# Eight-expert mixture layer: the last expert's tokens finished in slot order, the other rows combined and stored while that expert runs

**Profiler page.** One profiled execution on the slowest core, in us unless ns is written; L12 is line 12 of the kernel. 1 busy time (PEld: TensorE's weight loads), 2 busy tenths in 40 slices (PEclk: granted clock), 3 DMA queues, 4 the chain that ended last, 5 costly groups with the idle time before them and its releaser, 6 DMA issues.

```text
span 4091.5 us, 87398 instructions; the slowest of 8 cores (4053.7 to 4091.6 us)
## 1 busy us (share of the span) xinstructions
PE 3859.8 (94%) x31301; PEld 2318.6 (57%) x31301; DVE 1565.2 (38%) x3326; ACT 1846.0 (45%) x2699; POOL 881.8 (22%) x1001
## 2 busy tenths in 40 slices
PE   6999999999899999999999999959999999999994
PEld 2666555444444444666555444546767768677672
DVE  5566556422412214566656422531212112112134
ACT  4799999722412213899999622311111111111112
POOL 1112333333100001113333333321211121112201
PEclk9999999999999999999999999979999999999997
DMA  5001221131763341001121131749989989889987
GB/s 142 10 8 33 54 49 38 43 60 32 192 133 96 80 97 47 10 8 43 44 50 37 45 57 28 155 75 154 169 152 161 163 154 158 153 145 164 179 182 230
DMA packets 116508, 391.50 MB, mean 96 GB/s; under 512 B 19184, under 2 KB 30960, under 8 KB 97904
## 3 DMA queue, kind: packets, MB, share of 16 engines
q0 software_dynamic: 65008, 275.09, 38.7%
q1 hardware_dynamic: 51072, 110.65, 8.4%
HBM read 576.98 MB, written 49.61 MB: 153 GB/s over the span
## 4 chain that ended last, share of the span: by engine, by line
PE 82%; DMA 5%; issue 4%; DVE 4%; ACT 3%; POOL 1%; DVEq 0%; SPq 0%; another core or an unknown queue 0%; ACTq 0%; POOLq 0%
PE ps L2342 18%; PE ps L2367 10%; PE ps L1693 8%; PE ps L1884 7%; PE ps L876 6%; PE ps L852 5%; PE ps L1707 4%; PE ps L1906 4%; PE ps L928 3%; PE ps L853 2%; PE ps L932 1%; PE ps L1777 1%; PE ps L955 1%; PE ps L772 1%; ACT PT L1108 1%
## 5 line engine op out<-in xcount | busy, mean ns | idle before, releaser
L1108 ACT ACTIVATE PT<-ps 128x1024 bf16<-128x1024 f32 x1024 | 1024.2, 1035 | 102.1 <-PE ps L853 87.3
L2342 PE MATMUL ps<-xgT,wgu_t 128*128 128x256 bf16 (+1 forms) x7168 | 836.2, 280 | 14.1 <-DMA wgu_t<-wE 8.3
L2342 PEld LDWEIGHTS ps<-xgT,wgu_t 128*128 128x128 bf16 x7168 | 704.1, 98 | 146.3 <-issue 15.4
L2442 ACT ACTIVATE sge<-ps 128x304 f32<-128x304 f32 x448 | 166.4, 421 | 665.0 <-PE ps L2342 655.1
L2367 PE MATMUL ps<-wdn_t,aT 128*128 128x512 bf16 x2072 | 455.5, 379 | 3.4 <-DVE yst L2483 3.4
L2507 DVE TENSOR_TENSOR aT<-ps,sge 128x304 bf16<-128x304 f32 x448 | 191.8, 470 | 617.9 <-PE ps L2342 582.2
L1693 PE MATMUL ps<-hT,wm_t 128*128 128x512 bf16 x1536 | 366.2, 382 | 0.0
L2367 PEld LDWEIGHTS ps<-wdn_t,aT 128*128 128x128 bf16 x2072 | 200.8, 98 | 239.6 <-issue 7.1
L1884 PE MATMUL ps<-hT,wf_t 128*128 128x512 bf16 x1408 | 304.7, 379 | 0.0
L1719 ACT ACTIVATE sg<-ps,vec 128x512 bf16<-128x512 f32 x192 | 131.7, 687 | 355.8 <-PE ps L1693 353.9
L1693 PEld LDWEIGHTS ps<-hT,wm_t 128*128 128x128 bf16 x1536 | 151.1, 98 | 183.5 <-issue 3.9
(11 more groups left out here) (311 smaller groups left out, 6048.8 us busy)
## 6 DMA issues: line engine op xcount, KB each, us to landing
wgu_t<-wE POOLq DMA_DIRECT2D x112, 1024.0 KB
wdn_t<-wEd POOLq DMA_DIRECT2D x112, 512.0 KB
wf_t<-wF POOLq DMA_DIRECT2D x22, 1024.0 KB, 8.7
ropeAt<-ropeA SPq DMA_DIRECT2D x40, 512.0 KB, 4.2
wm_t<-wM POOLq DMA_DIRECT2D x48, 384.0 KB, 4.7
xrb<-x SPq DMA_DIRECT2D x19, 512.0 KB, 5.9
x<-xrb SPq DMA_DIRECT2D x16, 512.0 KB, 6.4
xrc<-x SPq DMA_DIRECT2D x16, 512.0 KB, 5.0
```

The source lines that it names most:

```text
L1108: e.activation(out=t.PT[sl % 3][:], in_=src, func=AF.Exp, scale=scale).then_inc(s.ex.h, 1)
L2342: ins = e.matmul(ps[banks[2 * v + i]][:, 0:b - a], wv[:, v, c, k, :], t.xgT[:, k, a:b], start=(k == 0), stop=(k == 7))
L2442: e.activation(out=t.sge[n % 3][:, 0:HALF], in_=ps[GU_BANKS[ch % 2][i]][:, 0:HALF], func=AF.Silu).then_inc(s.es.h, 1)
```

**Timings so far.**

| quantity | value |
|---|---|
| median of 3 runs | 4088.43 us (4088.18 to 4096.91) |
| the profiled execution, its time and the slowest core's span | 4093.16 us, 4091.6 us |
| spans of cores 0 to 7 | 4064.8, 4075.3, 4060.4, 4091.5, 4091.6, 4067.6, 4053.7, 4066.1 us |
| granted TensorE clock, mean of a core | 0.978 to 0.981 |
| TensorE matmuls busy | 3859.8 us, 94% of the span |
| VectorE, ScalarE busy | 1565.2 us, 1846.0 us |
| share of the chain that ended last | TensorE 82%, DMA 5%, issue 4%, VectorE 4%, ScalarE 3% |
| DMA and HBM | 391.50 MB in packets; HBM read 576.98 MB, written 49.61 MB |

**Reference program.**

```python
def rmsnorm(x, g):
    y = x * lax.rsqrt(jnp.mean(x * x, axis=-1, keepdims=True) + EPS)
    return y * g

def moe_ffn(h, w_router, w_e_gate, w_e_up, w_e_down):      # N_EXPERTS 8, TOP_K 2, D_FF_EXPERT 3584
    logits = jnp.einsum('btd,de->bte', h, w_router)
    top_v, top_i = lax.top_k(logits, TOP_K)
    top_w = jax.nn.softmax(top_v, axis=-1)
    gate = jnp.einsum('btk,btke->bte', top_w, jax.nn.one_hot(top_i, N_EXPERTS))
    out = jnp.zeros_like(h)
    for e in range(N_EXPERTS):
        out = out + gate[..., e:e + 1] * swiglu(h, w_e_gate[e], w_e_up[e], w_e_down[e])
    return out

# layer 1:
x = x + moe_ffn(rmsnorm(x, g_ffn[1]), ...)
return rmsnorm(x, g_final)
```

**Modification.** In the routing stage the residual is also stored to DRAM as `x3` (2048 rows of 4 KB). Early in layer 1 the 4096 token rows of each `yt` tensor are filled with copies of `x`, 16 DMAs of 1 MB, so that a row that has not been written holds finite numbers. Each slot's table entry gets a fourth word, the output row: the token, or for an unused slot a spare row behind the 2048 tokens (the output tensor grows by 608 rows, and the host drops them).

Expert 6 (the last but one) now carries the adding of all first rows, two per odd chunk from chunk 11 and 16 of them behind chunk 27 and its token copies; expert 7 carries all second rows in the same way. The last expert scatters nothing to `yt`. Its tokens' residual and their other expert's rows are gathered in slot order from `x3` and `yt` while its first half runs, the scaled PSUM tiles are added to them, and they are normed in slot order and scattered to the output. All 16 token tiles are normed and stored during that expert's down projection; the rows of its own tokens in them are overwritten by the last scatter, which waits for those stores. The squares of the norm run behind the chunks, with one Ln and one Exp for all 16 tiles.

The core of the diff (left out: the packing and table entries, the new tiles, the waits renumbered for them, and the larger output):

```diff
@@ -1609,6 +1613,10 @@
         elif kind == "lc" and a == (0, 0, 0) and l == 1:
             e.dma_start(out=t.tab[:], in_=dr["ropeB"][:, :]).then_inc(s.ropeB.h, 16)
+            for r in range(16):
+
+                half, at, src = r // 8, r % 8 * 512, r % 4 * 512
+                e.dma_start(out=dr[f"yt{half}"][at:at + 512, :], in_=dr["x"][src:src + 512, half * 512:half * 512 + 512]).then_inc(s.mt0.h, 16)
         elif kind == "n1" and a[1] == 0:
@@ -2238,6 +2249,10 @@
         e.wait_ge(s.cast.h, s.cast.at(tt))
         e.dma_start(out=dr["h3"][TT(tt), :], in_=t.hbr[tt % 3][:]).then_inc(s.h3[tt % 3].h, 16)
+        if tt >= 4:
+            for i in range((tt - 4) * 4 // 3, (tt - 3) * 4 // 3):
+                e.wait_ge(s.radd.h, s.radd.at(i, 1))
+                e.dma_start(out=dr["x3"][TT(i), :], in_=t.xres[:, i, :]).then_inc(s.xr[3].h, 16)
@@ -2270,6 +2285,19 @@
 DN_LEAVE = ((0, 1, 2, 3, 4), (3, 4, 0, 1, 2))
 DN_ACT = (1, 3)
+
+
+NQ = 3 * 4 * NT
+NLN = NQ + NT
+NZ = NLN + 2
+CZ = 4 * NT
+CGO = CZ + 2 * CAPT + 1
+CSUM = CGO + CAPT
+
+
+def rows_at(ch):
+
+    return range(ch - 11, min(32, ch - 9)) if ch < 27 else range(16, 32)
@@ -2430,7 +2458,12 @@
     token_copy(0, 1)
     token_copy(0, 3)
-    y = 0
+
+    def squares(tt):
+        e.wait_ge(s.comb.h, s.comb.at(32 + 2 * tt + 1))
+        if tt >= 2:
+            e.wait_ge(s.nrm.h, s.nrm.at(NQ + tt - 2))
+        e.activation(out=t.sq3[tt % 2][:], in_=t.xres[:, tt, :], func=AF.Square, accum_out=t.ssq[:, tt:tt + 1]).then_inc(s.nrm.h, 1)
     for ex in range(NEXP):
@@ -2440,9 +2473,12 @@
                     e.wait_ge(s.ea.h, s.ea.at(n - 3))
                 e.activation(out=t.sge[n % 3][:, 0:HALF], in_=ps[GU_BANKS[ch % 2][i]][:, 0:HALF], func=AF.Silu).then_inc(s.es.h, 1)
-        if ex + 1 < NEXP:
-            token_copy(ex + 1, 1)
-            token_copy(ex + 1, 3)
+            if ex == NEXP - 1 and ch % 2 and ch >= 13:
+                squares((ch - 13) // 2)
+        if ex == NEXP - 1:
+            break
+        token_copy(ex + 1, 1)
+        token_copy(ex + 1, 3)
         for half in range(2):
@@ -2453,9 +2489,31 @@
                     sc = t.mtab[ex % 2][0:w, col, 2:3].bitcast(F32)
                     e.activation(out=t.yst[pos][0:w, :], in_=ps[DN_BANKS[half][i]][0:w, :], func=AF.Copy, scale=sc).then_inc(s.eya.h, 1)
-    for tt in range(NT):
-        e.wait_ge(s.comb.h, s.comb.at(48 + tt))
-        norm_act(K, e, t.sq3[tt % 2], t.xres[:, tt, :], 4, tt)
+    for tt in range(8, NT):
+        squares(tt)
+
+    e.wait_ge(s.nrm.h, s.nrm.at(NQ + NT - 1))
+    e.activation(out=t.ssq[:], in_=t.ssq[:], func=AF.Ln, bias=t.epsb[:, 0:1], scale=1.0 / D).then_inc(s.nrm.h, 1)
+    e.wait_ge(s.nrm.h, s.nrm.at(NLN))
+    e.activation(out=t.ssq[:], in_=t.ssq[:], func=AF.Exp, scale=-0.5).then_inc(s.nrm.h, 1)
+
+    for half in range(2):
+        for k, i in enumerate(DN_LEAVE[half]):
+            w = tile_rows(i)
+            n = 5 * half + k
+            if n == 0:
+                e.wait_ge(s.comb.h, s.comb.at(CZ + 2 * CAPT))
+            e.wait_ge(*left(s, NEXP - 1, half, i))
+            e.wait_ge(s.nrm.h, s.nrm.at(NZ + n - 2))
+            e.activation(out=t.sq3[n % 2][0:w, 0:512], in_=t.zx[i][0:w, half * 512:half * 512 + 512], func=AF.Square, accum_out=t.zs[0:w, half, i:i + 1]).then_inc(s.nrm.h, 1)
+    e.wait_ge(s.comb.h, s.comb.at(CSUM))
+    e.activation(out=t.zs[:, 0, :], in_=t.zs[:, 0, :], func=AF.Ln, bias=t.epsb[:, 0:1], scale=1.0 / D).then_inc(s.nrm.h, 1)
+    e.wait_ge(s.nrm.h, s.nrm.at(NZ + 10))
+    e.activation(out=t.zs[:, 0, :], in_=t.zs[:, 0, :], func=AF.Exp, scale=-0.5).then_inc(s.nrm.h, 1)
+    e.wait_ge(s.nrm.h, s.nrm.at(NZ + 11))
+    for i in range(CAPT):
+        w = tile_rows(i)
+        e.activation(out=t.zx[i][0:w, 0:512], in_=t.zl[2 * i][0:w, :], func=AF.Copy, scale=t.zs[0:w, 0, i:i + 1]).then_inc(s.nrm.h, 1)
@@ -2482,18 +2540,35 @@
                 e.tensor_scalar(out=t.yst[pos][0:w, :], in0=ps[DN_BANKS[half][i]][0:w, :], scalar1=sc, scalar2=None, op0=ALU.mult).then_inc(s.eyd.h, 1)
-    def first_rows(n):
-        tt, half = n // 2, n % 2
-        e.wait_ge(s.yg[n % 4].h, s.yg[n % 4].at(n // 4))
+    def add_rows(n):
+
+        tt, half = n % 32 // 2, n % 2
+        if n == 0:
+            e.wait_ge(s.xr[3].h, x3_stored())
+        e.wait_ge(s.yg[n % 5].h, s.yg[n % 5].at(n // 5))
+        if n >= 32:
+            e.wait_ge(s.comb.h, s.comb.at(n - 32))
         x = t.xres[:, tt, half * 512:half * 512 + 512]
-        e.tensor_tensor(out=x, in0=t.ygt[n % 4][:], in1=x, op=ALU.add).then_inc(s.comb.h, 1)
-
-    def second_rows(n):
-        half, tt = n // 16, n % 16
-        e.wait_ge(s.yg[n % 8].h, tail_at(s, n))
-        e.wait_ge(s.comb.h, s.comb.at(2 * tt + half))
-        x = t.xres[:, tt, half * 512:half * 512 + 512]
-        e.tensor_tensor(out=x, in0=t.ytl[n % 20][:], in1=x, op=ALU.add).then_inc(s.comb.h, 1)
+        e.tensor_tensor(out=x, in0=t.ygt[n % 5][:], in1=x, op=ALU.add).then_inc(s.comb.h, 1)
+
+    def final(tt):
+        if tt == 0:
+            e.wait_ge(s.nrm.h, s.nrm.at(NLN + 1))
+            e.wait_ge(s.gain.h, s.gain.at(4))
+        x = t.xres[:, tt, :]
+        e.scalar_tensor_tensor(out=x, in0=x, scalar=t.ssq[:, tt:tt + 1], in1=t.gain3[:], op0=ALU.mult, op1=ALU.mult).then_inc(s.fin.h, 1)
+
+    def last_leave(half):
+
+        ex = NEXP - 1
+        for i in DN_LEAVE[half]:
+            w, col = tile_rows(i), tile_col(i)
+            e.wait_ge(s.ed.h, s.ed.at(ex * 14 + half * 7 + 6))
+            e.wait_ge(s.comb.h, s.comb.at(CZ + 2 * CAPT - 1))
+            sc = t.mtab[ex % 2][0:w, col, 2:3].bitcast(F32)
+            z = t.zx[i][0:w, half * 512:half * 512 + 512]
+            e.scalar_tensor_tensor(out=z, in0=ps[DN_BANKS[half][i]][0:w, :], scalar=sc, in1=z, op0=ALU.mult, op1=ALU.add).then_inc(left(s, ex, half, i)[0], 1)
+
     for i in (0, 2, 4):
@@ -2505,34 +2580,49 @@
                     e.wait_ge(s.eg.h, s.eg.at(2 * C + 1))
                 e.tensor_tensor(out=at_cols(t, ch, i * HALF, i * HALF + HALF), in0=ps[GU_BANKS[ch % 2][2 + i]][:, 0:HALF], in1=t.sge[n % 3][:, 0:HALF], op=ALU.mult).then_inc(s.ea.h, 1)
-            if ex == NEXP - 1 and ch % 2 and ch >= 5:
-                first_rows(ch - 5)
-                first_rows(ch - 4)
-        if ex + 1 < NEXP:
-            for i in (0, 2, 4):
-                token_copy(ex + 1, i)
-        else:
-            for n in range(24, 32):
-                first_rows(n)
+            if ex >= NEXP - 2 and ch % 2 and 11 <= ch < 27:
+                for n in rows_at(ch):
+                    add_rows(32 * (ex - NEXP + 2) + n)
+        if ex == NEXP - 1:
+            break
+        for i in (0, 2, 4):
+            token_copy(ex + 1, i)
+        if ex == NEXP - 2:
+            for n in rows_at(27):
+                add_rows(n)
         leave(ex, 0)
-        if ex == NEXP - 1:
-            for n in range(16):
-                second_rows(n)
         leave(ex, 1)
-    for tt in range(NT + 1):
-        if tt < NT:
-            second_rows(16 + tt)
-        if tt:
-            e.wait_ge(s.nrm.h, s.nrm.at(3 * (64 + tt - 1) + 2))
-            if tt == 1:
-                e.wait_ge(s.gain.h, s.gain.at(4))
-            x = t.xres[:, tt - 1, :]
-            e.scalar_tensor_tensor(out=x, in0=x, scalar=t.ssq[:, tt - 1:tt], in1=t.gain3[:], op0=ALU.mult, op1=ALU.mult).then_inc(s.fin.h, 1)
-
-
-def tail_at(s, n):
-
-    return s.yg[n % 8].at((8 if n % 8 < 4 else 0) + n // 8)
+    for n in rows_at(27):
+        add_rows(32 + n)
+    for tt in range(2):
+        final(tt)
+    e.wait_ge(s.xs.h, s.xs.at(CAPT * NEXP + 3 * CAPT - 1))
+    for i in range(CAPT):
+        w = tile_rows(i)
+        for half in range(2):
+            z = t.zx[i][0:w, half * 512:half * 512 + 512]
+            e.tensor_tensor(out=z, in0=t.zl[2 * i + half][0:w, :], in1=z, op=ALU.add).then_inc(s.comb.h, 1)
+    e.memset(t.zs[:], 1.0).then_inc(s.comb.h, 1)
+    last_leave(0)
+    for i in range(CAPT):
+        w = tile_rows(i)
+        e.wait_ge(*left(s, NEXP - 1, 0, i))
+        e.tensor_tensor(out=t.zl[2 * i][0:w, :], in0=t.zx[i][0:w, 0:512], in1=t.gain3[0:w, 0:512], op=ALU.mult).then_inc(s.comb.h, 1)
+    for tt in range(2, NT):
+        final(tt)
+    last_leave(1)
+    e.wait_ge(s.nrm.h, s.nrm.at(NZ + 9))
+    e.tensor_tensor(out=t.zs[:, 0, :], in0=t.zs[:, 0, :], in1=t.zs[:, 1, :], op=ALU.add).then_inc(s.comb.h, 1)
+    e.wait_ge(s.nrm.h, s.nrm.at(NZ + 11))
+    for i in range(CAPT):
+        w = tile_rows(i)
+        z = t.zx[i][0:w, 512:1024]
+        e.scalar_tensor_tensor(out=z, in0=z, scalar=t.zs[0:w, 0, i:i + 1], in1=t.gain3[0:w, 512:1024], op0=ALU.mult, op1=ALU.mult).then_inc(s.fin.h, 1)
+
+
+def x3_stored():
+
+    return (2 + 16 + NT) * 16
@@ -2554,6 +2644,26 @@
             e.indirect_dma_start(out=t.xs[0:w, i, :], out_offset=None, in_=dr["h3"],
                                  in_offset=bass.IndirectOffsetOnAxis(ap=t.mtab[ex % 2][0:w, tile_col(i), 0:1], axis=0)).then_inc(s.xs.h, 16)
+
+    def last_rows():
+
```

(98 more changed lines are left out.)

**After the run.** The kernel now needs 0.56% more time.

The changed kernel is slower: 4115.6 us median of 8 runs against 4093.02 us of the kernel before, ratio 1.0056 with a 95% interval of 1.0039 to 1.0073, so about 23 us. So taken, the changed kernel took 4103.4 to 4127.8 us, the kernel before 4079.8 to 4098.0. A core's span scatters by some 9 us from one execution of the changed kernel to the next, so a core mean over two or three executions is good to 2 or 3 us, an estimate.

A forecast was written before the change was run, and what follows sets the result against it. TensorE was taken to bound the kernel until the last expert's down projection ends, then a tail. 36 us off the tail less 16 (stalls 15, hidden traffic 1) gains 20 us: 4068 us, range 4054 to 4082.

The forecast's parts named there:

- The tail would shrink by 36 us, from 54 to about 18: Behind the last matmul: scatter to yt, reload and 16 norms leave; slot-tile work of about 18 us stays, 36 us less.
- Expert 6's 16 adds would hold TensorE for 9 us: After expert 6's last token copy: 16 VectorE adds at 1.1 us end near 3850; TensorE waits about 9 us.
- Expert 7's adds would hold it for 5 to 6 us: Behind expert 7's chunks: adds, squares, norms and gathered-row adds let the first tile leave near 4012, 5 to 6 us late.
- Fill and x3 stores hidden, 1 us: The stores and the traffic of x3 and of the fill were taken as hidden, costing 1 us.
- The strongest way to slower that the prediction named: Last down projection: crowded DMA engines, late weights, scatter waiting for 8 MB of stores; over 36 us back, 4100 us; slower 0.04.

**Why the prediction was wrong.**

It forecast 4068 us and 20 us gained; measured were 4115.6 us (median) and 23 us lost. Step by step:

- **The tail would shrink by 36 us, from 54 to about 18.** Right in mechanism and nearly in size: 56.3 to 21.8 us in the mean of the cores, 34.5 us. Adds of 0.68 us each, squares, one Ln and Exp, and scatters issued 1.3 us apart came as forecast; behind the last scatter's instruction the core took 7.4 us to end, where 3 to 5 were taken.
- **Expert 6's 16 adds would hold TensorE for 9 us.** Right in mechanism, too small: 14.8 us in the mean, up to 16.3. The prediction took 1.1 us per add from the old place of the adds; on core 4 the 16 now took from 3875.0 to 3897.4, 1.4 us each, as their rows came late, beside the down projection's weights. With 59 of the 64 row loads cut to a sixteenth of their rows, 9.5 us of the wait were left, the prediction's number. With the adds moved behind the scaling of the tiles the wait was gone, and about half of it came back in the next expert.
- **Expert 7's adds would hold it for 5 to 6 us.** Too small again: 13.8 us. The forecast does not follow from its own terms, either: 18, 2.5, 2.6 and 7 us behind 3976 give 4006 and not 4012, and TensorE wants the tile at about 4007, so they amount to no wait. On core 4 the 16 adds took 27 us, from 4032.5 to 4059.6, not 18; the other terms came near (2.8, 2.5 and 6.1 us), so those 9 us are about the whole of this core's wait of 10.1. A second path that the prediction did not price ends at the same moment: the gathers of the slot rows, the rows of expert 7's own tokens. With three rows added per odd chunk, and so 8 adds fewer in front, the wait fell only to 10.3 us, and VectorE stood idle 15 to 20 us for them.
- **Left out: the order on the queues.** The prediction put it at nothing, and it made the largest single wait, 17.3 us in the mean. SyncE issues expert 7's slot table only behind the row load that waits for the adds of chunk 21; GpSimd's gather waits for the table, and the weights of expert 6's last chunks are issued behind the gather. The prediction looked at what VectorE's new work delayed, and not at what the new loads delay in their own queue. With the rows' traffic gone and the order kept, 14.7 to 16.9 us remained; with the table load issued seven row loads earlier and the traffic kept, 7.8 us in the mean; with both, and the other two orders altered too, 4.0 us, where the kernel before has up to 4.3. So the order makes the whole wait by itself. By the difference of the last two, the full row loads in front of the earlier table cost about 4 us.
- **Fill and x3 stores hidden, 1 us.** Wrong for the fill: put alone into the kernel before, it cost 10.7 us in the core mean, in a stage whose DMA share was only 0.05 before. The stores of x3 were not run by themselves.
- **Left out: the clock.** TensorE restarts at 1.2 GHz after each long wait: about 3 us each for the two ahead of a second half, some 6 us in all. Over the whole stretch only 3.8 us are left when TensorE's longer waits are taken off, so part of it was given back somewhere.

The main cause: the change moved the cost of combining rows from behind the last matmul, where it took 34.5 us, to places where TensorE has to wait for it, 45.8 us in three waits on every core, with a restart at half rate behind each, and paid some 10 us more for the fill. With the rows' traffic removed and the three orders altered, and all else of the change kept (its combined rows are not the reference's), the kernel ran at 0.9987 of the time before and 36 us (core mean) faster than the changed kernel, with a tail of 22.0 us: the shorter tail is real, and the row handling took it back, and more. The strongest way to slower that the prediction named, a crowded last down projection and late stores at the end, came true only in part: rows and gathers did come late there, but the final scatters issued 1.3 us apart as soon as their tiles were ready, with no wait for the stores.

What stays open: how much the gathers of the slot rows would give back if they were issued earlier, which was not tried; what the stores of x3 cost by themselves; and how much of the slow landing of rows and table is their queue and how much the weights beside them.

**What to carry to other kernels.**

Work moved off the tail is free only if nothing that the bottleneck needs stands behind it in program order, on any queue: go through each queue that gets new loads, and ask which small transfer (a table, an index list) now stands behind a load that waits for compute. Price a moved load by its landing time at its new place, beside the weights. Where two paths end at one wait, shorten both before judging either.

**What the runs showed that was not expected.**

- Sixteen DMAs from DRAM to DRAM, 16 MB in all, stop TensorE in a stage that waits for no data of them. With the fill, every core shows waits in which the profile names nothing that was waited for ("issue"), 3.3 to 10.3 us in all from 1610 to 1720 us in the kernel before with the fill alone, 2.5 to 9.0 in the changed kernel, against at most 0.7 us before; core 3 has one of 8.3 us:

```profile
1650.23 0.58 PE L852 MATMUL ps<-qb,khA 128*128 128x512 bf16 x1 [8.26 <-issue]
```

  These waits end just behind a transfer on the queue that the profile names "instruction". On core 3 its second transfer from 1600 us on starts at 1637.0 us before and at 1646.3 us with the fill, inside that wait. The DMA queues of core 3 from 1646 to 1649 us (packets, MB, share of the 16 engines):

```profile
q1 hardware_dynamic: 233, 0.47, 95.9%
q8 instruction: 1, 0.02, 5.2%
```

  From 1600 to 1720 us the eight cores have 14 unnamed waits over 1.5 us with the fill alone and 12 in the changed kernel, and every one of them ends 1.1 to 1.7 us after a 16 KB transfer of that queue has ended. So TensorE most likely stood without instructions, whose loads came late beside the fill. No run moved those loads alone.
- A table of a few KB took up to 25.7 us to land behind row loads on its own queue, at most 10.6 us in the kernel before, without them.
